# Two squared-ReLU MLPs by seven products: VectorE's weight sums moved behind the addition of the third bank

## What was changed

In an up quad the weight sum moves from the front of the quad to the place right behind c22. In a down quad the first of the two sums moves behind c22 and its settling, the second behind c11 and its settling. The same pairs are summed in the same quad, by the same instructions.

```diff
                 def up(c, f):
 
                     n, w = layer * QUADS + c * (FQ + DQ) + f, c * WQ + f
-                    sum_weights(base, w + 2)
                     sums(n)
                     if f:
                         pair_hid(f - 1, (layer * CHUNKS + c) * FQ + f)
                     nothing = lambda: None
-                    outs(n, w + 1, hid[:, f, 2], hid[:, f, 1], hid[:, f, 5], nothing, nothing, nothing)
+                    outs(n, w + 1, hid[:, f, 2], hid[:, f, 1], hid[:, f, 5], lambda: sum_weights(base, w + 2), nothing,
+                         nothing)
 
                 def down(c, j):
 
                     n, w = layer * QUADS + c * (FQ + DQ) + FQ + j, c * WQ + FQ + KW * j
-                    for i in range(2, 2 + KW):
-                        if w + i < CHUNKS * WQ:
-                            sum_weights(base, w + i)
                     if c == CHUNKS - 1 and j:
                         next_norm(2 * j - 2)
                         next_norm(2 * j - 1)
...
                     def after22():
                         settle(3, 2 * j + 1, high)
+                        if w + KW < CHUNKS * WQ:
+                            sum_weights(base, w + KW)
                         product(n, 2)
                         V.tensor_tensor(cq[:, 0], B[4][:, 0:LO], std[:, low], ALU.mult).then_inc(sem("c11_read"), 1)
                         dve.wait_ge(sem("c11_read"), n + 1)
                         settle(0, 2 * j, low)
+                        if w + KW < CHUNKS * WQ:
+                            sum_weights(base, w + KW + 1)
```

## The computation

```
h = h + out
h = h + sq_relu_mlp(rms_norm(h, norm_mlp), w_up, w_down)

def sq_relu_mlp(h, w_up, w_down):
    u = jnp.maximum(h @ w_up, 0)
    return (u * u) @ w_down
```

## Where the time went without the edit

| | us |
|---|---|
| three timed runs | 2014.29, 2023.57, 2024.0 (median 2023.57) |
| the profiled execution | 2015.31, of which span 2013.5 |
| TensorE busy | 1870.3 (93%) |
| VectorE busy | 1067.6 (53%) |
| ScalarE busy | 355.0 (18%) |
| chain that ended last | TensorE 72%, DMA 13%, VectorE 11% |

### Profiler output for the unedited kernel

How to read it: one execution, slowest core, us unless ns; L and a number is a source line. 1 busy time by engine, 2 the same in 40 slices (tenths; PEclk the granted TensorE clock), 3 DMA queues, 4 the chain that set the end, 5 groups by cost and what they waited for, 6 DMA issues and landing times.

```text
span 2013.5 us, 23900 instructions
## 1 busy us (share of the span) xinstructions
PE 1870.3 (93%) x8882; PEld 1567.4 (78%) x8882; DVE 1067.6 (53%) x2013; ACT 355.0 (18%) x856; POOL 124.2 (6%) x140
## 2 busy tenths in 40 slices
PE   7999999988998689878999999999999999999995
PEld 5777697777777578767888878888887878888884
DVE  4444643466434244333578877878745444445454
ACT  2222001112200022000122322222210122002200
POOL 0000220000000000000101111011100000000001
PEclk9999958899998889988999999999999999999997
DMA  6111431033652646432121222212303464222121
GB/s 244 60 53 58 162 105 55 23 102 138 225 196 93 244 151 222 175 143 77 63 97 64 76 97 86 97 42 97 117 33 115 147 251 147 84 105 84 63 84 43
DMA packets 46818, 227.43 MB, mean 113 GB/s; under 512 B 6312, under 2 KB 9400, under 8 KB 43648
## 3 DMA queue, kind: packets, MB, share of 16 engines
q1 hardware_dynamic: 37312, 123.74, 17.7%
q0 software_dynamic: 9264, 102.29, 14.1%
q10 hardware_dynamic: 144, 0.09, 0.0%
HBM read 210.78 MB, written 82.40 MB: 146 GB/s over the span
## 4 chain that ended last, share of the span: by engine, by line
PE 72%; DMA 13%; DVE 11%; issue 2%; ACT 2%; SPq 0%; POOL 0%; DVEq 0%; ACTq 0%
PE bank L514 28%; PE bank L901 27%; DMA ring<-units 11%; PE bank L1092 2%; PE bank L991 2%; PE bank L656 2%; PE bank L969 1%; PE bank L1020 1%; PE bank L616 1%; PE bank L600 1%; DVE rstd L1432 1%; PE bank L1004 1%; PE bank L1025 1%; DMA gath<-cache_k 1%; DVE ssum L1695 1%
## 5 line engine op out<-in xcount | busy, mean ns | idle before, releaser
L514 PE MATMUL bank<-hn,ring 128*128 128x260 f32 x2304 | 550.7, 392 | 5.9 <-DVE hn L1450 4.9
L514 PEld LDWEIGHTS bank<-hn,ring 128*128 128x128 f32 x2304 | 432.1, 193 | 76.3 <-issue 14.4
L901 PE MATMUL bank<-hid,ring 128*128 128x260 f32 x1024 | 231.0, 382 | 0.0
L901 PEld LDWEIGHTS bank<-hid,ring 128*128 128x128 f32 x1024 | 194.6, 190 | 29.9
L901 PE MATMUL bank<-hid,ssum 128*128 128x260 f32 x768 | 186.0, 400 | 33.9 <-DVE cq L1735 33.9
L901 PEld LDWEIGHTS bank<-hid,ssum 128*128 128x128 f32 x768 | 153.4, 200 | 61.5 <-DVE cq L1735 36.0
L1695 DVE TENSOR_TENSOR ssum<-ring 128x512 f32<-128x512 f32 x64 | 44.3, 691 | 163.0 <-DMA ring<-units 162.1
L901 PE MATMUL bank<-hn,ring 128*128 128x260 f32 x512 | 125.1, 387 | 5.6 <-DVE hnt L1709 5.6
L901 PE MATMUL bank<-hnt,ring 128*128 128x260 f32 x512 | 124.7, 386 | 0.0
L901 PE MATMUL bank<-hnt,ssum 128*128 128x260 f32 x512 | 118.7, 384 | 0.0
L901 PEld LDWEIGHTS bank<-hn,ring 128*128 128x128 f32 x512 | 98.3, 192 | 21.7 <-DVE hnt L1709 6.4
(11 more groups left out here) (338 smaller groups left out, 2308.6 us busy)
## 6 DMA issues: line engine op xcount, KB each, us to landing
ring<-units SPq DMA_DIRECT2D x224, 512.0 KB, 4.1
out_win_k<-cache_k POOLq DMA_DIRECT2D x8, 4094.0 KB, 16.1
out_win_v<-cache_v POOLq DMA_DIRECT2D x8, 4094.0 KB, 16.0
ss<-ssm POOLq DMA_DIRECT2D x8, 1024.0 KB, 5.2
out_ssm<-ss POOLq DMA_DIRECT2D x8, 1024.0 KB, 5.8
gath<-cache_k POOLq DMA_DIRECT2D x24, 256.0 KB, 4.1
gath<-cache_v POOLq DMA_DIRECT2D x24, 256.0 KB, 3.7
h<-xT SPq DMA_DIRECT2D x4, 520.0 KB, 5.9
```

The source lines that it names most:

```text
L514: x = mm(half(n), ring[:, s, k], src[:, first + k, cols], start=start and k == blocks[0], stop=last and k == blocks[-1])
L901: x = mm(bank[:, 0:LO], weight(m, w, q % (DC // 2)), operand(m, q), start=q == 0 and m not in (2, 3), stop=q == every - 1, skip_group_chec ...
```

## Forecast, written ahead of the run

TensorE bounds the kernel, busy 93%, with holes in the MLPs where c22 waits behind late loads. Losses of 87.2 us less 7.8 staying gain 79.4, giving 1936 by profile; 1938 us put down, range 1924 to 1964.

## Measured

The edit saved 3.7% of the run time.

| | before | changed |
|---|---|---|
| runs, median us | 2019.69 (2014.29 to 2024.0, 4 runs) | 1944.36 (1940.63 to 1947.34, 4 runs) |
| ratio, 95% interval | | 0.9627, [0.9592, 0.9663] |
| the profiled execution | 2015.31, span 2013.5 | 1947.34, span 1945.6 |

The changed kernel is faster, inside the range, 6 us above the point of the prediction. The windows of the changed kernel answer to the earlier trace rows; the columns are the same: us, PE, PEld, DVE, ACT, POOL busy, PEclk, DMA share, GB/s.

The account below looks back on a forecast made before the run.

Parts of the forecast that it names:

- The chain: Down quad beside a copy, first MLP: load landing 17.3 us after issue held c22; TensorE stood still 6.9 us before product 3.
- What goes: Stalls at product 3 in both MLPs: of 87.2 us lost, all but 7.8 us go.
- The costs put at nothing: Undisturbed quads: up quad's c12 still in time; down quad's c11 0.9 us and c12 0.4 us later, costing nothing.
- What stays: First MLP, sum of the first up quad after the down quads: 5.9 us stall, 1.9 for the clock, 7.8 us.
- The sum: Both MLPs: 87.2 us lost less 7.8 staying gives a 79.4 us gain, 1936 against the profiled execution.
- its last step: Whole program: 8.3 us between profiled execution and median go if longer stalls, else the median is 1944; 1938 put down.
- A: Down quads and the up quad after them: loads land later, waits return for c11 or c12; middle 1955, chance 0.17.
- C: At product 3: c22 late for another reason, so it waits as before; no change, 2015 us, chance 0.04.
- D: First up quad after the down quads: loads there within 12 us, the 7.8 us go too; 1928 us, chance 0.05.
- equal halves: Loads beside a copy: DMA engines shared equally between queues, so a load lands after about 8.2 us.
- B: Copy queue: two copies in flight, loads land after 33.7 us; slower, 173 us lost instead of 87, 2101 us, chance 0.03.

Follow-up runs that it names:

- Runs 3 and 4: The sixteen 4 MB cache copies left out, in this order: of the changed kernel, 1933.65 us, ratio 0.9554; of the kernel before, 1936.74 us, ratio 0.9573.
- runs 1 and 2: Kernel before, in this order: with only the up quads changed, 1985.17 us, ratio 0.9818; with only the down quads changed, 1977.49 us, ratio 0.9771.
- run 6: The changed kernel itself, unaltered, measured again as yardstick: 1943.68 us, ratio 0.960, with before at 2023.0 us.
- Run 8: Kernel before with the first MLP's cache copies sent two at a time, every tenth unit: 2052.1 us, one run, before 2024.3 beside it.

## Looking back

### Why the prediction was right

**The chain.** That a load landing 17 us late held c22, and c22 product 3, was the step on which all rested. Runs 3 and 4 show it from the side of the cause (take the copies away and the old order loses 6.1 us), runs 1 and 2 from that of the order (each half removes its own stalls and no others). One reading was coarse: the four loads of the earlier trace rows are two pairs, and only three of them are late (last section).

**What goes.** All stalls at product 3, five in down quads, and in the up quads all with the second quads of the MLPs: gone, as said. The costs put at nothing were nothing: undisturbed quads last 12.27 and 24.55 us with the sum at its new place, and c11 at 609.47 was not missed.

**What stays.** Predicted: one stall, in the second up quad of the second chunk, at product 5, ended by line 1738, 5.9 us and 1.9 for the clock, 7.8. Measured: one stall at that place and by that line, 6.2 us in the waits, 8.4 by the quad.

**The sum.** 79.4 us predicted, 79.0 measured in the quads, 2023.0 - 1943.68 = 79.3 between the medians of run 6, 75.3 between those of the first comparison, whose before had 2019.69.

**What was mis-sized.** The 6 us by which the point was low come from its last step: 8.3 us between the profiled execution and the median of the runs, which I said go with the stalls or else stay and give 1944, and of which I put down only 2. They stayed. The eleven profiles of this study show that at least part of this offset lies outside the stalls. The first quad of the first MLP ends between 469.85 and 478.79 us (before: 471.92), although no edit touches TensorE's or VectorE's list ahead of that quad; between the MLPs 654.87 to 660.17 us pass (before: 655.60). The profile of before is 0.7 and 4.0 us under the medians of these, 4.7 of the 8.3; the changed profile is 6.2 and 0.4 us above. The rest I did not place.

**The rivals.** A did not come: loads landed 17.35 us after issue in the down quad, although the copies now start 24.55 us apart (24.05 idle, 0.50 issuing). C is refuted by run 4, D by the 10.93 us of the wait that stayed: a load behind a copy does not land after the 8.2 us that the prediction worked out for equal halves; here 18.8 us passed from the first issue to the sum. The error was in the halves: DMA engines do take turns packet by packet in this trace, but a packet of the copy is sixteen times as large as one of a load (last section). B's condition, two copies in flight, never came in the changed kernel. Run 8 also sizes the landing that I had put at 33.7 us (two copies end to end): 29.7 us.

**What the profile should show.** 0.98 or more of the granted clock in the first MLP: 0.98. Some 410 us from its first to its last record: 456.53 to 867.80, 411.3.

### What to carry to other kernels

In an engine's in-order list, a wait for a late load belongs behind the last thing that the bottleneck engine needs soon, and as far ahead of the load's own use as that allows; what counts is not how long the wait is but what is queued behind it and when that is wanted. Work it out place by place: the same move cost nothing in every quad but one, an up quad whose loads were issued only as it began, and there moving one sum by another quad gave the last 8 us. And set the gain against medians, with the parts that the change does not touch compared separately: here two single profiles understated it by 11 us.

### What the runs showed of the hardware that was not expected

**The same code at another clock.** Unchanged stretches of the program differ from run to run by several us, with TensorE busy throughout. Of the stretch shown above the timelines tell the matmuls' own durations, before and then changed:

```profile
194.72 7.28 PE L514 MATMUL bank<-hn,ring 128*128 128x260 f32 x32
```

```profile
194.76 10.27 PE L514 MATMUL bank<-hn,ring 128*128 128x260 f32 x32
```

The same 32 records, started 0.04 us apart in the span, take 3 us longer, at a granted clock of 1.00 and 0.74 in the window. What decides between the two the rows do not say.

**A load issued behind a copy lands when the copy has landed.** A load of 512 KB lands 4.1 us after its issue in the median. The DMA view of one down quad, 590 to 625 of the kernel before (issues: count, KB each, median us to landing):

```profile
out_win_k<-cache_k POOLq DMA_DIRECT2D x1, 4094.0 KB, 15.8
ring<-units SPq DMA_DIRECT2D x4, 512.0 KB, 17.1
```

The same view of the first of the four loads alone (594.2 to 594.3):

```profile
ring<-units SPq DMA_DIRECT2D x1, 512.0 KB, 3.8
```

Only this load was issued ahead of the copy, by 0.13 us, and it landed as if there were no copy. The other three were issued behind the copy; the first sum, which needs one of them, starts at 611.52, 1.3 us after the copy has landed. The trace has this throughout: at all 16 copies the load issued 0.1 us ahead landed after 3.3 to 3.9 us, and the 42 loads issued while a copy was under way landed 0.5 to 4.2 us after it. Issuing a quad's loads ahead of its copy might therefore remove the late landings themselves; no run here tried it.

A down quad with two copies, 600 to 640 of kernel 8:

```profile
out_win_k<-cache_k POOLq DMA_DIRECT2D x2, 4094.0 KB, 22.7
ring<-units SPq DMA_DIRECT2D x4, 512.0 KB, 29.4
```

The two copies land 16.3 and 29.2 us after their issue, and the three later loads land about with the second or after it.

How the DMA engines divide their time stands in the same view for 596.7 to 608.3 of the kernel before, in which all of the copy's data packets start (queue: packets, MB, share of the 16 engines; q0 carries the copy, q1 the loads):

```profile
DMA packets 144, 4.45 MB, mean 384 GB/s; under 512 B 16, under 2 KB 16, under 8 KB 80
...
q0 software_dynamic: 64, 4.19, 97.9%
q1 hardware_dynamic: 80, 0.26, 6.5%
```

The copy moves 64 packets of 65.5 KB. Of the 80 packets on the loads' queue 16 are under 512 B, and the other 64 carry 0.26 MB, 4.1 KB each. So the queues take turns one packet for one packet, and by bytes the copy gets sixteen times as much. Of the 1.6 MB that the three later loads carry at most 0.26 move in this stretch, and the rest behind the copy.
